# The second layer's prompt attention begun inside the first layer's sample experts

## The diff under test

While the sample's experts of the first layer run, the second layer's q, k and v of the two prompt tiles are computed, one block a step from step 66 on (half of its products ahead of the step's weighted sums, half behind them), and from step 70 on every second step begins the attention of two heads for one tile. What the 16 steps have no room for (blocks 14 and 15, and the last three of eight attention parts) runs after them, between the next layer's first products. The second layer's own attention then holds only the sample, two heads at a time in the two halves of the partitions, with the same weights loaded a second time. The buffers for this are taken from the ring: its thirteenth buffer is one of the weights' from pick 164 on in place of a buffer free from the start; three buffers leave it at pick 248 and one at pick 306. Both layers share the ring's plan. The norm of the prompt tiles comes earlier, and table and rotary work is split accordingly.

```diff
-JOIN = [0] * 10 + [84, 160, 0]
+JOIN = [0] * 10 + [84, 160, 164]
+LEAVE = [PICKS] * 4 + [248, PICKS, 248, 248] + [PICKS] * 4 + [PICKS - 14]
 SLOT_OF, PREV, NTH = [], [], []
 for _p in range(PICKS):
-    _last = [max([q for q in range(_p) if SLOT_OF[q] == r], default=r - len(JOIN)) if JOIN[r] <= _p else PICKS
+    _last = [max([q for q in range(_p) if SLOT_OF[q] == r], default=r - len(JOIN)) if JOIN[r] <= _p < LEAVE[r] else PICKS
              for r in range(len(JOIN))]
     _r = _last.index(min(_last))
     PREV.append(max(_last[_r], -1))
     NTH.append(SLOT_OF.count(_r))
     SLOT_OF.append(_r)
 RING_USES = [SLOT_OF.count(r) for r in range(len(JOIN))]
+LAST_USE = [max(p for p in range(PICKS) if SLOT_OF[p] == r) for r in range(len(JOIN))]
+PAIRS = HEADS // 2
+BLOCKS = 2 * HEADS
+SUBS = 2 * PAIRS
+FIRST_BLOCK, FIRST_SUB = 2, 6
+ROTARY_AT = [min((p for p in range(PICKS) if PREV[p] >= GROUP * (BEGIN_T[2] + FIRST_BLOCK + 2 * u + 2 - u % 2)),
+                 default=PICKS) for u in range(SUBS)]
...
+                def sample_weights(g):
+                    w = (WQKV, SWQ)[g % 2]
+                    if g == 1:
+                        sp.wait_ge(*so_sb.at(l, 1))
+                        sp.wait_ge(*pl_ev.at(l, RC))
+                    if g >= 2:
+                        sp.wait_ge(*nz_ps.at(l - 1, BLOCKS + g - 1))
+                    for k in range(2):
+                        sp.dma_start(w[k].rearrange("p c n -> p (c n)"), qkv_w[l, 2 * g + k]).then_inc(qkv_in[g % 2].sem, 16)
...
+                if l:
+                    sample_weights(0)
+                    past_keys(0)
+                    past_values(0)
+                    sample_weights(1)
+                    for g in range(1, PAIRS):
+                        if g + 1 < PAIRS:
+                            sample_weights(g + 1)
+                        past_keys(g)
+                        past_values(g)
...
+                if l + 1 < DEPTH:
+                    sp.wait_ge(*uv_free.at(l, LAST_USE[7] + 1))
...
+                    for h in range(HEADS):
+                        if h == 0:
+                            sp.wait_ge(*nt_ev.at(l + 1, TURNS))
+                        elif h == 1:
+                            sp.wait_ge(*uv_free.at(l, LAST_USE[4] + 1))
+                        else:
+                            sp.wait_ge(*nz_ps.at(l, 2 * (h - 1)))
+                        sp.dma_start(WQKV[h % 2].rearrange("p c n -> p (c n)"), qkv_w[l + 1, h]).then_inc(nw_in[h % 2].sem, 16)
+                    sp.wait_ge(*uv_free.at(l, LAST_USE[12] + 1))
...
+            def next_rotary(l, u):
+                g, t = divmod(u, 2)
+                z = NZ[g % 2][:, t]
+                pool.wait_ge(*nz_ev.at(l, 4 * g + 3 + t))
+                rotate_part(l, u, z, t)
+                pool.dma_start(k_prompt[l + 1, 0, t * P:(t + 1) * P, 2 * g:2 * g + 2].rearrange("p h m d -> p h (m d)"),
+                               z[:, :, HW:2 * HW]).then_inc(nkv_out[g % 2].sem, 16)
...
+            def next_qkv(l, b, cs=range(KC)):
+                h, t = divmod(b, 2)
+                if cs[0] == 0:
+                    pe.wait_ge(*nw_in[h % 2].at(l, h // 2 + 1))
+                    if b:
+                        pe.wait_ge(*nz_ev.at(l, b))
+                for c in cs:
+                    i = pe.matmul(bank(0, 0, 3 * HW), HT[:, c, t * P:(t + 1) * P], WQKV[h % 2][:, c, :],
+                                  start=c == 0, stop=c == KC - 1)
+                if cs[-1] == KC - 1:
+                    i.then_inc(nz_ps.sem, 1)
+            def next_turns(l, u):
+                g, t = divmod(u, 2)
+                pe.wait_ge(*nrot_done.at(l, 2 * (u + 1)))
+                for k in range(2):
+                    for i in range(2):
+                        m = pe.transpose(bank(1, (2 * k + i) * P, (2 * k + i + 1) * P),
+                                         NZ[g % 2][:, t, i, k * HW:(k + 1) * HW], ident[:, :])
+                m.then_inc(nt2_ps.sem, 1)
+            def next_scores(l, u):
+                t = u % 2
+                pe.wait_ge(*nqk_ev.at(l, u + 1))
+                if u:
+                    pe.wait_ge(*no_ev.at(l, u))
+                for i in range(2):
+                    for keys in range(t + 1):
+                        for m in range(2):
+                            d = slice(m * HD, (m + 1) * HD)
+                            a = (i * (t + 1) + keys) * P
+                            mm = pe.matmul(bank(2 + m, a, a + P), NQK[t][d, 0, i, :], NQK[keys][d, 1, i, :],
+                                           start=True, stop=True, skip_group_check=True)
+                pe.drain().then_inc(ns_ps.sem, 1)
...
+            def next_values(l, u):
+                g, t = divmod(u, 2)
+                pe.wait_ge(*npt_ev.at(l, u + 1))
+                for i in range(2):
+                    for c in range(t + 1):
+                        m = pe.matmul(bank(2, i * P, (i + 1) * P), NPT[:, i, c * P:(c + 1) * P],
+                                      NZ[g % 2][:, c, i, 2 * HW:3 * HW], start=c == 0, stop=c == t)
+                m.then_inc(no_ps.sem, 1)
...
+            def sample_qkv(l, g):
+                w = (WQKV, SWQ)[g % 2]
+                if g >= 2:
+                    pe.wait_ge(*nz_ev.at(l - 1, BLOCKS + g - 1))
+                pe.wait_ge(*qkv_in[g % 2].at(l, g // 2 * 2 + 2))
+                for c in range(KC):
+                    for k in range(2):
+                        i = pe.matmul(bank(g % 2, 0, 3 * HW)[k * CHUNK:(k + 1) * CHUNK],
+                                      HT[:, c, SEQ:SEQ + DEC_SEQ], w[k][:, c, :],
+                                      start=c == 0, stop=c == KC - 1, skip_group_check=True)
+                pe.drain().then_inc(nz_ps.sem, 1)
...
+            def next_head_work(l, k):
+                if next_begins(k) is not None:
+                    next_turns(l, next_begins(k))
+                if next_block(k) is not None:
+                    next_qkv(l, next_block(k), range(KC // 2))
+                if next_begins(k) is not None:
+                    next_scores(l, next_begins(k))
+                if next_ends(k) is not None:
+                    next_values(l, next_ends(k))
...
+                    for g in range(PAIRS):
+                        sample_turns(l, g)
+                        if g + 1 < PAIRS:
+                            sample_qkv(l, g + 1)
+                        if g:
+                            sample_probs(l, g - 1)
+                        sample_scores(l, g)
+                        if g:
+                            sample_values(l, g - 1)
+                    pe.wait_ge(*nz_ev.at(l - 1, BLOCKS + PAIRS))
+                    gate(l, 0, 0)
+                    gate(l, 0, 1)
+                    sample_probs(l, PAIRS - 1)
+                    gate(l, 0, 2)
+                    sample_values(l, PAIRS - 1)
...
-                    if s == BEGIN_T[2]:
+                    k = s - BEGIN_T[2]
+                    if k == 0:
+                        if l + 1 < DEPTH:
+                            pe.wait_ge(*nt_ev.at(l + 1, TURNS))
                         fold(l, 1)
+                    if k == FIRST_BLOCK:
+                        pe.wait_ge(*x_done.at(l, 2))
+                        if l + 1 < DEPTH:
+                            pe.wait_ge(*nt_ev.at(l + 1, 2 * TURNS))
+                    if l + 1 < DEPTH:
+                        next_head_work(l, k)
                     if s + AHEAD < CHUNKS:
                         chunk(l, s + AHEAD)
                     experts(l, s)
+                    if l + 1 < DEPTH and next_block(k) is not None:
+                        next_qkv(l, next_block(k), range(KC // 2, KC))
+                    if l + 1 < DEPTH and next_begins(k) is not None:
+                        next_probs(l, next_begins(k))
...
-                    if s == GROUPS - 2 and l + 1 < DEPTH:
+                    if k == -3 and l + 1 < DEPTH:
+                        pe.wait_ge(*sc_ev.at(l, Q_BLOCKS))
+                        norm_turn(l + 1, 0, [0])
+                    if k == 1 and l + 1 < DEPTH:
                         pe.wait_ge(*x_done.at(l, 2))
-                        norm_turn(l + 1, 0, [0, 1])
+                        norm_turn(l + 1, 0, [1])
                 pe.drain().then_inc(layer_done.sem, 1)
+                if l + 1 < DEPTH:
+                    next_turns(l, 5)
+                    next_qkv(l, 14, range(KC // 2))
                 fold(l, 2)
                 if l + 1 < DEPTH:
+                    next_qkv(l, 14, range(KC // 2, KC))
+                    next_scores(l, 5)
+                    next_qkv(l, 15)
                     first_ff(l + 1, slice(0, SEQ))
+                    next_probs(l, 5)
                     norm_turn(l + 1, 0, [2])
...
+            def next_z(l, b):
+                h, t = divmod(b, 2)
+                g, i = divmod(h, 2)
+                if g >= 2 and b % 4 == 0:
+                    act.wait_ge(*no_ps.at(l, 2 * (g - 1)))
```

(170 more changed lines are left out.)

321 lines of the change are left out of this document (290 added, 31 removed).

## What the kernel has to compute

```python
def layer(x, ...):
    h = rmsnorm(x, norm1_g)
    z = h @ w_in                      # xa, ga, xq, q, k, v, gates
    ...                               # mixer A (recurrence), mixer B (pooling)
    q = rotary(qf.reshape(B, T, N_HEADS, 2, HEAD_DIM), pos)
    k = rotary(kf.reshape(B, T, N_HEADS, 2, HEAD_DIM), pos)
    # prompt: keys of the prompt alone, block-causal by chunks of 64
    # sample: 256 cached keys and the 64 new ones
    # p = softmax(s[0]) - lam * softmax(s[1]);  o = p @ v
    o = rmsnorm(o, subln_g) * (1.0 - lam_init)
    m = g[:, :, 0] * (ya @ proj_a) + g[:, :, 1] * (yb @ proj_b) + g[:, :, 2] * (yc @ proj_c)
    x = x + m @ w_out
    return x + peer(rmsnorm(x, norm2_g), peer_wq, peer_subkeys, peer_u, peer_v)

def peer(...):                        # 8 heads, 16 picks of a head and token
    act = gelu(einsum('nd,nhkd->nhk', xb, u[ib]))
    return einsum('nhk,nhkd->nd', gb * act, v[ib])
```

## The kernel as it stood

| what | value |
|---|---|
| time, median of three (lowest, highest) | 2517.15 us (2516.43, 2521.64) |
| the profiled execution: its own time, its span | 2519.52 us, 2517.6 us |
| PE busy, PEld, DVE, ACT, POOL | 67%, 39%, 62%, 26%, 32% of the span |
| granted TensorE clock, mean | 0.795 |
| moved by DMA | 852.78 MB, mean 339 GB/s |
| the gathers' queue | 677.24 MB, 65.2% of the 16 engines' span |
| chain that ended last, by engine | DMA 36%, PE 24%, DVE 14%, issue 7%, PEld 7% |

### Its profile

How to read it: one execution, slowest core, us unless ns; L and a number is a source line. 1 busy time by engine, 2 the same in 40 slices (tenths; PEclk the granted TensorE clock), 3 DMA queues, 4 the chain that set the end, 5 groups by cost and what they waited for, 6 DMA issues and landing times.

```text
span 2517.6 us, 41566 instructions
## 1 busy us (share of the span) xinstructions
PE 1698.7 (67%) x15972; PEld 994.0 (39%) x15972; DVE 1563.4 (62%) x4298; ACT 650.6 (26%) x1667; POOL 801.4 (32%) x832
## 2 busy tenths in 40 slices
PE   7999987776666434434499999888666764333443
PEld 6555886654333100000165568766443440000000
DVE  2644156565767788887536531655666678888864
ACT  2423033331222222221133221333222222222211
POOL 0122022243433444435202110233334434444441
PEclk9999998988788655565599999999877885556556
DMA  6135849999999999999742357699999999999996
GB/s 217 65 108 187 302 182 418 416 412 418 420 420 417 419 420 416 418 407 416 327 155 73 131 192 284 252 417 416 418 419 419 419 420 419 414 418 416 394 421 249
DMA packets 156805, 852.78 MB, mean 339 GB/s; under 512 B 19312, under 2 KB 39280, under 8 KB 72640
## 3 DMA queue, kind: packets, MB, share of 16 engines
q0 software_dynamic: 95280, 677.24, 65.2%
q1 hardware_dynamic: 61328, 172.89, 18.6%
HBM read 843.35 MB, written 6.71 MB: 338 GB/s over the span
## 4 chain that ended last, share of the span: by engine, by line
DMA 36%; PE 24%; DVE 14%; issue 7%; PEld 7%; PEldq 4%; POOL 3%; ACT 3%; DVEq 2%; SPq 0%; ACTq 0%; POOLq 0%
DMA MIX_RINGS<-in_peer_uv_dram,IDX 24%; DMA W<-in_peer_uv_dram,IDX 8%; PE ps L762 7%; PEld ps L830 4%; PEldq L1005 3%; PE ps L1052 3%; DVE MIX_RINGS L1610 3%; PE ps L780 3%; DMA SPARE<-in_peer_uv_dram,IDX 2%; DVE W L1610 2%; POOL MIX_RINGS L711 2%; PE ps L768 2%; DVEq L1454 2%; PE ps L790 1%; PE ps L812 1%
## 5 line engine op out<-in xcount | busy, mean ns | idle before, releaser
L711 POOL DMA_INDIRECT MIX_RINGS<-in_peer_uv_dram,IDX x368 | 405.2, 1101 | 784.4 <-PEq L1005 471.3
L1003 PE MATMUL ps<-MIX_RINGS,DG 32*32 32x512 f32 x5888 | 432.6, 884 | 318.0 <-ACT DG L1252 297.6
L1003 PE MATMUL ps<-W,DG 32*32 32x512 f32 x2688 | 217.8, 933 | 198.7 <-ACT DG L1252 189.0
L1610 DVE CUSTOM_DVE_ANT_0 MIX_RINGS<-MIX_RINGS 128x1024 f32<-128x1024 f32 x208 | 251.6, 1225 | 95.1 <-DMA MIX_RINGS<-in_peer_uv_dram,IDX 88.8
L1610 DVE CUSTOM_DVE_ANT_0 MIX_RINGS<-MIX_RINGS,WQKV_E 128x1024 f32<-128x1024 f32 x160 | 195.2, 1226 | 154.6 <-DMA MIX_RINGS<-in_peer_uv_dram,IDX 149.4
L1252 ACT ACTIVATE DG<-eyes,WV 128x32 f32<-128x32 f32 x640 | 153.1, 309 | 521.3 <-DVEq L1623 521.3
L1003 PEld LDWEIGHTS ps<-MIX_RINGS,DG 32*32 32x32 f32 x5888 | 67.9, 123 | 539.7 <-ACT DG L1252 377.5
L711 POOL DMA_INDIRECT W<-in_peer_uv_dram,IDX x168 | 189.6, 1128 | 279.8 <-PEq L1005 218.5
L1246 ACT ACTIVATE GV<-AV 128x4 f32<-128x4 f32 x160 | 32.9, 205 | 785.0 <-DVEq L1611 784.9
L830 PE MATMUL ps<-HT,W 128*128 128x192 f32 x768 | 153.8, 364 | 70.9 <-issue 49.6
L830 PEld LDWEIGHTS ps<-HT,W 128*128 128x128 f32 x768 | 146.2, 217 | 78.7 <-issue 78.6
(11 more groups left out here) (281 smaller groups left out, 2994.0 us busy)
## 6 DMA issues: line engine op xcount, KB each, us to landing
W<-in_merge_w_dram SPq DMA_DIRECT2D x40, 1024.0 KB, 5.1
W<-in_merge_w_dram SPq DMA_DIRECT2D x60, 512.0 KB, 13.2
WQKV_E<-in_qkv_w_dram SPq DMA_DIRECT2D x16, 1536.0 KB, 7.3
W<-in_query_w_dram SPq DMA_DIRECT2D x16, 1024.0 KB, 12.0
W<-in_w_in_dram SPq DMA_DIRECT2D x12, 1024.0 KB, 11.3
W<-in_query_w_dram SPq DMA_DIRECT2D x20, 512.0 KB
W<-in_out_w_dram SPq DMA_DIRECT2D x8, 1024.0 KB, 17.6
MIX_RINGS<-in_out_w_dram SPq DMA_DIRECT2D x6, 1024.0 KB, 10.0
```

The source lines that it names most:

```text
L711: pool.indirect_dma_start(UV[r], None, table, bass.IndirectOffsetOnAxis(IDX[:, n % ROUTED, j:j + 1], 0))\
L1003: pe.matmul(ps[o:o + QUAD, n:n + 512], w[a:a + QUAD, :], v[a:a + QUAD, d * 512:(d + 1) * 512], start=p == BEGIN_T[t] * GROUP, stop=False, ...
L1610: dve.tensor_tensor_reduce(u, u, HN[t], 1.0, 0.0, ALU.mult, ALU.add, AV[:, j:j + 1])
```

## Measured

New time over old: 1.0236, so slower.

The kernel with the change takes 2577.29 us (median of 4 runs, 2575.43 to 2579.55) against 2516.98 us (median of 4, 2516.43 to 2521.64): a ratio of 1.0236, 95% interval 1.0218 to 1.0254. It is slower by 60 us.

What follows compares the result with a forecast made beforehand. Transfers were taken to bound the first layer's sample experts, PE the second layer's attention. 62 - 48 - 4 gave about 10 us gained, up to 30 if pairs stay near the transfers' bound; taken as 17: 2500 us, range 2458 to 2538.

Steps and rivals of the forecast that it cites:

- a gain of 62 us in the second layer: Second layer: attention shrinks from 165 to 83 us, moved work gives back about 20 us, leaving about 62 us gained.
- 48 us in the first layer's sample experts: First layer's sample experts: five slower pairs and four further steps cost 58 us, less some 10 for overlap.
- 4 us for the smaller ring of buffers: Both layers: the smaller ring of buffers costs about 4 us.
- 30 us a pair: First layer's sample experts: 18 us for a step beginning an attention part, 12 for the one ending it; 24 by transfers.
- the allowance: First layer's sample experts: room to overlap takes some 10 us off the 58 us of added cost.
- A half block: First layer's sample experts: scores stand behind half a block of projections, 2.6 us, while VectorE waits amid its dots.
- The steps ahead of the pairs: First layer's sample experts: four further steps, outside the five pairs, cost 2 us more each.
- The work put between the feed-forward products and behind the experts: Second layer: blocks 14 and 15 and attention work between the feed-forward products give back about 20 us of gain.
- the bounds of the two stretches before the change: First layer's sample experts bound by transfers, DMA share 1.01; second layer's attention by PE, busy 49.1 of 50 us.
- the strongest way to the other side: First layer's pairs form a 35 us serial chain at low PE clock, adding 25 us, about 2530 us; no separate chance.

## Looking back

### Why the prediction was wrong

The forecast was 2500 us, faster by 17, with a range to 2538; measured were 2577.29 us, slower by 60. It set a gain of 62 us in the second layer against 48 us in the first layer's sample experts and 4 us for the smaller ring of buffers, and rounded the difference of 10 up to 17.

**The main cause of the measured time.** The sample's experts of the first layer went from 156.7 to 243.4 us, +86.7 us, and the second layer gave back only 30.5. The largest piece of the 86.7 that the runs show is a closed chain, 30.8 us. The attention's vector work stood between a step's dot products and its weights: scores behind the previous step's weighted sums and a whole block of projections on TensorE, dots behind the scores, weights behind the dots, sums behind the weights. A pair of steps took 33.3 us on average instead of 20, with VectorE waiting up to 10.9 us for scores and TensorE busy only 21 to 23 us of it. With that vector work moved behind the step's weights, and nothing left out, a pair took 26.1 us, the stretch 212.6 and the kernel 2549.19. With four of the eight attention parts left out the stretch took 209.4 us and the kernel 2546.76: nearly the same, so it was mainly the place of this work that cost the time. Behind the chain stand the transfers: 9.4 MB of weights left unloaded saved 3.8 us with the chain in place and 14.3 us without it. That leaves 41.6 us which no run divides; the other weights and stores, TensorE's blocks, the shorter ring and GpSimd, whose rotary work stands ahead of its gathers, are its candidates. So the chain is not the whole loss: without it the kernel is still 32 us slower than before.

**The step that failed first** was the term of 48 us for the sample's experts. It measured 86.7. Its mechanism, scores behind half a block and the previous sums with VectorE waiting in the middle of its dots, was the right one, but it was sized at 30 us a pair, and 10 us more were taken off for overlap. In the chain of waits each member waits for the one before it, and there was no such overlap: a pair took 33.3 us, and from the maxima of the first attention part's scores to the end of the stretch passed 165.5 us, where five pairs less the allowance make 140. A half block was put at 2.6 us; in the chain it took 2.8 us at one place and 4.7 at another, at a granted clock of 1.00 and 0.60. The steps ahead of the pairs were put at 8 us more. From the second tile's addition to those maxima the kernel now takes 77.9 us, about 14 more than six and a half steps of 9.8 us (156.7/16). The run that left only weights unloaded made this 72.7 us, so part of it is transfers.

**The second failed step** was the gain in the second layer, 62 us; it was 30.5. The attention there was to shrink from 165 to 83 us. It took 106 us, from the sample's first projections at 1436.7 us to the turns of its output at 1543.0. The forecast had named the 12.6 MB of weights that are loaded a second time and priced no wait for them. The buffer of the second pair of heads is free only when the pooling is through, and in the chain of waits stand 10.3 us and 10.2 us of bare loading, for the second and the fourth pair. With the loads left out for three of four pairs these 106 us became 85, the stretch from the sample's addition fell from 198.0 to 177.0 us, and the kernel to 2553.74. So 21 of the 23 us missing in the attention are these loads. The 106 us also hold 13 us, 1442 to 1455, in which TensorE is busy 5.2 us while VectorE works on the recurrence and the pooling for 11.2; what that costs was not tested. The work put between the feed-forward products and behind the experts was put at 20 us. From the sample's addition to the attention it is 91.7 us (1345.0 to 1436.7) against 63.6 before (1261.9 to 1325.5), 28 us more. TensorE's busy time in it rose by 20 us, from 60.6 to 80.2, as forecast; it also stood idle 11.5 us, 5.0 of them waiting for VectorE's normalizing of an attention part and 4.6 for an activation of ScalarE. That these waits are the other 8 us was not tested.

**What held:** the bounds of the two stretches before the change, which are readings of its trace and no forecast; the chain as the mechanism; and, named as the strongest way to the other side, a serial chain of 35 us a pair, where 33.3 were measured. That rival was to come with TensorE's clock still low, and the clock was 0.79 to 0.84. Its time of 2530 us was too low because it kept the second layer's gain at 62 us and the allowances of the sum. All outcomes slower than before had a chance of 0.31 together, though the written sum of 30 us a pair was itself a chain already over the transfers' 24. The smaller ring was put at 4 us; the second layer's experts took 1.0 and 2.5 us more, which does not contradict it, but no run changed the ring alone.

**The half blocks**, the detail of this variant, were not the harm: with the blocks whole behind the sums the kernel took 2591.74 us, 14 more than with halves on both sides. TensorE then idles 0.69 us for ScalarE's copy before the scores and before the values, at most 7 us in five pairs; the rest of the 14 stays open.

### What to carry to other kernels

Work that is to fill a stretch bound by transfers should not sit inside the loop that frees the buffers: before moving it there, write down which engine's in-order stream the foreign work enters and whether a result of it is awaited between two links of that loop. If it is, the links add up though every engine has idle time (here TensorE was busy 21 to 23 of 33 us); behind the last link the same instructions took 30.8 us less. Do this also for the engine that issues the transfers: here GpSimd issued no gather for 26 us, since rotary work stood ahead of the next one. And price each load at the moment when its buffer is free as well as by its bytes: 9.4 MB of weights cost 3.8, 14.3 or 21.0 us, by what they stood beside.

### What the runs showed of the hardware

With TensorE busier (64% to 69% of a pair of steps instead of 40%) the granted clock in the sample's experts was 0.79 to 0.84 instead of 0.57. Half a block, four products of 128 x 384 in eight instructions, took 4.71 us where the granted clock was 0.60 (1203 to 1208 us) and 2.82 us right after, where it was 1.00 (1208 to 1212 us). ScalarE's change from the exponential to the gelu cost 1.28 us and no more. With the attention's vector work moved behind the weights, transfers held 412 GB/s over 26 us with loads of weights among the gathers, close to the 420 of gathers alone. The Trainium skill, Perfetto Trace Analysis, Roofline, says that a single core's transfers are bounded by its 16 DMA engines, about 435 GB/s together; the trace agrees, with 436 GB/s in the fullest slice of 4.1 us between 1180 and 1345 us of the kernel after, and at most 421 in the longer windows.
